# Lag products two groups ahead in four banks, the last three groups turned on TensorE, all w_glu loads in one round

## The diff under test

`lags(ct)` writes all eight products into the banks 4 to 7 at once, where one ScalarE copy and one VectorE addition take them, and it runs a group further ahead. The modulation row moves to bank 1 and behind `y_all`. Groups 5, 6 and 7 of the gelu's output are no longer stored to DRAM and read back: `v_turn` multiplies them by shifted identity columns (`pick`), 64 products a group, summed in banks 6 and 7, and `v_out` copies these into `vgT`. All four w_glu loads are issued in the fifth round. The waits follow. The diff, with most unchanged lines left out:

```diff
--- before.py
+++ after.py
...
+        pick = wkqs[:, 2048:3968].rearrange("p (s x) -> p s x", x=240)
+        lagv = psall[0:16, 2048:4096].rearrange("p (g x) -> p g x", g=8)
...
             def t_in(ct):
-                sp.wait_ge(m_trc, 6 * ct + 6)
-                sp.wait_ge(m_K, 4 * ct + 4)
+                sp.wait_ge(m_trc, 3 * ct + 1)
+                sp.wait_ge(m_K, ct + 1)
...
+            t_in(1)
...
-                if ct < 7:
-                    t_in(ct + 1)
...
+                if ct < 6:
+                    t_in(ct + 2)
...
-                if ct == 6:
-                    sp.wait_ge(m_vw, 128 * 6)
-                    sp.wait_ge(m_proj, 32)
-                    for c2 in range(6):
-                        sp.dma_start(out=vgT[:, c2, :], in_=vgd[c2].rearrange("g c s x -> (g c) (s x)")).then_inc(m_vr, 16)
-                if ct == 7:
-                    sp.wait_ge(m_vw, 128 * 7)
-                    sp.dma_start(out=vgT[:, 6, :], in_=vgd[6].rearrange("g c s x -> (g c) (s x)")).then_inc(t_w, 16)
-                sp.wait_ge(m_gelu, ct + 1)
-                for s in range(8):
-                    sp.dma_start(out=vgd[ct].rearrange("g c s x -> s c g x")[s], in_=vgsh[16 * s:16 * s + 16, :, :]).then_inc(m_vw, 16)
+                if ct < 5:
+                    sp.wait_ge(m_gelu, ct + 1)
+                    for s in range(8):
+                        sp.dma_start(out=vgd[ct].rearrange("g c s x -> s c g x")[s], in_=vgsh[16 * s:16 * s + 16, :, :]).then_inc(m_vw, 16)
+            sp.wait_ge(m_vw, 128 * 5)
+            sp.wait_ge(m_proj, 32)
+            for c2 in range(5):
+                sp.dma_start(out=vgT[:, c2, :], in_=vgd[c2].rearrange("g c s x -> (g c) (s x)")).then_inc(m_vr, 16)
...
-                for i in range(2 * ct - 8, 2 * ct - 6):
-                    if ct >= 4:
+                    for i in range(4):
...
+                    pool.wait_ge(m_proj, 28)
+                    pool.memset(wkqs[:, 2048:3968], 0.0).then_inc(m_pool, 1)
+                    pool.wait_ge(m_pool, 6)
+                    pool.tensor_copy(out=pick[:, :, 112:128], in_=ident.rearrange("p (s c) -> p s c", c=16)).then_inc(m_pool, 1)
...
+            pool.wait_ge(m_ur[1], 128 * 3)
...
             def g_out(ct):
...
-                    n = 6 * ct + hf2
+                    n = 3 * ct + 1 + hf2
...
-                    act.activation(out=G[:, 4 * hf2:4 * hf2 + 4, :, :].rearrange("p g h x -> p (g h x)"), in_=ps[4 + n % 2].bitcast(BF16),
+                    act.activation(out=G[:, 4 * hf2:4 * hf2 + 4, :, :].rearrange("p g h x -> p (g h x)"), in_=ps[4 + hf2].bitcast(BF16),
...
             def k_out(ct):
...
-                for j in range(4):
-                    n = 6 * ct + 2 + j
-                    act.wait_ge(m_tr, n + 1)
-                    act.activation(out=Kb[:, 2 * j:2 * j + 2, 16:256], in_=ps[4 + n % 2][0:16, :].rearrange("p (g x) -> p g x", g=2)[:, :, 16:256],
-                                   func=AF.Copy).then_inc(m_trc, 1)
+                act.wait_ge(m_tr, 3 * ct + 1)
+                act.activation(out=Kb[:, :, 16:256], in_=lagv[:, :, 16:256], func=AF.Copy).then_inc(m_trc, 1)
             def y_out(ct):
...
-                if ct > 0:
+                if ct > 5:
+                    act.wait_ge(m_tr, 24 + 2 * (ct - 5))
+                elif ct > 0:
...
+            def v_out(ct):
+                for hf2 in range(2):
+                    act.wait_ge(m_tr, 25 + 2 * (ct - 5) + hf2)
+                    act.activation(out=vgT[:, ct, 512 * hf2:512 * hf2 + 512], in_=ps[6 + hf2], func=AF.Copy).then_inc(m_trc, 1)
...
+            k_out(0)
...
-            k_out(0)
...
-            u_out(1, range(4))
+            u_out(1, range(3))
+            k_out(1)
+            u_out(1, range(3, 4))
...
-                    u_out(ct + 2, range(4))
-                if ct < 7:
-                    k_out(ct + 1)
+                    u_out(ct + 2, range(3))
+                    k_out(ct + 2)
+                    u_out(ct + 2, range(3, 4))
+                    g_out(ct + 2)
+                y_out(ct)
...
-                    g_out(ct + 2)
...
-                y_out(ct)
+                if ct >= 5:
+                    v_out(ct)
         def m_vec(dve):
...
-                    dve.wait_ge(m_K, 4 * ct)
+                    dve.wait_ge(m_K, ct)
...
-                for j in range(4):
-                    n = 6 * ct + 2 + j
-                    dve.wait_ge(m_trc, n + 1)
-                    dve.tensor_tensor(out=Kb[:, 2 * j:2 * j + 2, 0:16], in0=ps[4 + n % 2][0:16, :].rearrange("p (g x) -> p g x", g=2)[:, :, 0:16],
-                                      in1=Dd[:, 2 * j:2 * j + 2, :], op=ALU.add).then_inc(m_K, 1)
+                dve.wait_ge(m_trc, 3 * ct + 1)
+                dve.tensor_tensor(out=Kb[:, :, 0:16], in0=lagv[:, :, 0:16], in1=Dd[:], op=ALU.add).then_inc(m_K, 1)
             def scan(ct):
...
-            mod_row(dve, 12, 0)
+            lag0(1)
+            mod_row(dve, 12, 1)
...
-                if ct < 7:
-                    lag0(ct + 1)
-                if ct in MOD_ROUND:
-                    mod_row(dve, MOD_ROUND[ct], 0)
+                    lag0(ct + 2)
...
+                if ct in MOD_ROUND:
+                    mod_row(dve, MOD_ROUND[ct], 1)
         def glu_bank(n):
...
-                    if tc == 0 and ct == 2:
+                    if tc == 1 and ct == 2:
...
-                    if tc == 0 and ct - 3 in MOD_ROUND:
+                    if tc == 1 and ct - 3 in MOD_ROUND:
...
-            def bank_free(n):
-                if n >= 2:
-                    pe.wait_ge(m_trc, n - 1)
-                    ct, j = (n - 2) // 6, (n - 2) % 6
-                    if j >= 2:
-                        pe.wait_ge(m_K, 4 * ct + j - 1)
             def g_turn(ct):
+                pe.wait_ge(m_ld[ct % 3], M_LD0[ct % 3] + 16 * (ct // 3 + 1))
+                pe.wait_ge(m_trc, 3 * ct + 1)
+                pe.wait_ge(m_K, ct + 1)
...
-                    n = 6 * ct + hf2
-                    bank_free(n)
-                    pe.wait_ge(m_ld[ct % 3], M_LD0[ct % 3] + 16 * (ct // 3 + 1))
-                    out_ = ps[4 + n % 2].bitcast(BF16).rearrange("p (g h x) -> p g h x", g=4, h=2)
+                    out_ = ps[4 + hf2].bitcast(BF16).rearrange("p (g h x) -> p g h x", g=4, h=2)
...
             def lags(ct):
...
-                for j in range(4):
-                    n = 6 * ct + 2 + j
-                    bank_free(n)
-                    for k in range(2):
-                        g = 2 * j + k
-                        mm = pe.matmul(ps[4 + n % 2][0:16, 256 * k:256 * k + 256], lhsT=Bst[:, 8 * ct + g, :], rhs=ctab[ct % 3][:, g, 0:256], start=True, stop=True)
-                    mm.then_inc(m_tr, 1)
+                pe.wait_ge(m_ld[ct % 3], M_LD0[ct % 3] + 16 * (ct // 3 + 1))
+                if ct > 0:
+                    pe.wait_ge(m_trc, 3 * ct)
+                if ct >= 3:
+                    pe.wait_ge(m_gelu, ct - 2)
+                for g in range(8):
+                    mm = pe.matmul(lagv[:, g, :], lhsT=Bst[:, 8 * ct + g, :], rhs=ctab[ct % 3][:, g, 0:256], start=True, stop=True)
+                mm.then_inc(m_tr, 1)
             def v_in(ct):
...
-                pe.wait_ge(m_trc, 6 * ct + 2)
+                pe.wait_ge(m_trc, 3 * ct + 3)
...
             def y_all(ct):
...
-                if ct > 0:
+                if ct > 5:
+                    pe.wait_ge(m_trc, 24 + 2 * (ct - 5))
+                elif ct > 0:
...
+            def v_turn(ct):
+                pe.wait_ge(m_gelu, ct + 1)
+                pe.wait_ge(m_pool, 7)
+                for s in range(8):
+                    for g in range(8):
+                        mm = pe.matmul(psall[:, 3072 + 128 * s:3200 + 128 * s], lhsT=pick[:, s, 112 - 16 * g:240 - 16 * g], rhs=vgsh[:, g, :],
+                                       start=(g == 0), stop=(g == 7))
+                    if s % 4 == 3:
+                        mm.then_inc(m_tr, 1)
             def mod(n, ct):
-                pe.wait_ge(m_uT, 2 * (4 * ct + 3))
-                mod_products(pe, n, 0)
+                pe.wait_ge(m_uT, 8 * ct + 8)
+                mod_products(pe, n, 1)
...
+            lags(0)
...
-            lags(0)
-            u_proj(1, range(4))
+            u_proj(1, range(3))
+            lags(1)
+            u_proj(1, range(3, 4))
...
+                lags(ct + 2)
...
-                lags(ct + 1)
+                g_turn(ct + 2)
+                y_all(ct)
...
-                g_turn(ct + 2)
-                y_all(ct)
-            lags(7)
-            y_all(6)
-            v_in(7)
+            v_turn(5)
...
-            pe.wait_ge(m_vr, 96)
+            pe.wait_ge(m_vr, 80)
...
-                glu_part(pe, n, range(6))
-            pe.wait_ge(m_trc, 48)
-            pe.wait_ge(m_K, 32)
+                glu_part(pe, n, range(5))
+            v_in(7)
+            y_all(6)
+            pe.wait_ge(m_trc, 26)
+            for n in range(2):
+                glu_part(pe, n, range(5, 6))
```

(16 more changed lines are left out.)

## The program it belongs to

```python
def s5_mixer(u, a_re, a_im, log_dt, b_re, b_im, c_re, c_im, d_skip, w_glu, b_glu):
    ...
    bu_re = jnp.einsum('bsgc,gpc->bsgp', uf, bb_re)
    bu_im = jnp.einsum('bsgc,gpc->bsgp', uf, bb_im)
    ...
    _, _, st_re, st_im = lax.associative_scan(combine, (ar_full, ai_full, bu_re, bu_im), axis=1)
    y = (jnp.einsum('bsgp,gcp->bsgc', st_re, c_re)
         - jnp.einsum('bsgp,gcp->bsgc', st_im, c_im))
    y = y + d_skip.astype(f32).reshape(SSM_GROUPS, SSM_GROUP) * uf
    y = y.reshape(bsz, s, SSM_WIDTH)
    vg = jax.nn.gelu(y)
    out = vg * jax.nn.sigmoid(vg @ w_glu.astype(f32) + b_glu.astype(f32))
    return out.astype(u.dtype)

def reference(...):
        h = rmsnorm(x, g_mix[l]) * (1.0 + sc1) + sh1
        proj = h @ w_in[l]
        ...
        y_ssm = s5_mixer(u, ...)
        y_att = dilated_attention(q, k, v, positions)
        y = jnp.concatenate([rmsnorm(y_ssm, g_ssm_out[l]), rmsnorm(y_att, g_attn_out[l])], axis=-1)
        x = x + gt1 * (y @ w_out[l])
        ...
        f = (jax.nn.silu(h @ w_gate[l]) * (h @ w_up[l])) @ w_down[l]
        x = x + gt2 * f
```

## The kernel as it stood

| | before |
| --- | --- |
| time, median of 3 runs | 2136.06 us (2132.28 to 2377.17) |
| the profiled execution's own time | 2145.46 us |
| span, slowest core (core 2) | 2143.9 us |
| span, all cores | 2107.7 to 2143.9 us |
| TensorE busy | 1804.7 us (84%) |
| VectorE, ScalarE, GpSimd busy | 846.7, 594.6, 356.9 us |
| first and last matmul of u_proj (L1309) | 762.06, 954.73 us |
| scan of group 7 starts on DVE | 974.86 us |
| read of groups 0 to 5 (vgT) issued by SP | 978.27 us |
| busy TensorE, granted clock, DMA share, 760 to 975 us | 168.56 us, 0.90, 0.85 |
| the same, 975 to 1030 us | 23.07 us, 0.66, 0.84 |
| one 128x512 matmul of the w_glu product, median | 379 ns |

### Its profile

The page is one execution under the profiler, slowest core; times in us unless marked ns, Lnnn a source line. Parts: engine busy times, 40 slices in busy tenths (PEclk is TensorE's granted clock), DMA queues, the critical chain, the costliest instruction groups (busy, mean ns, idle before and its releaser), DMA issues.

```text
span 2143.9 us, 28810 instructions; the slowest of 8 cores (2107.7 to 2143.9 us)
## 1 busy us (share of the span) xinstructions
PE 1804.7 (84%) x10149; PEld 870.6 (41%) x10320; DVE 846.7 (39%) x1544; ACT 594.6 (28%) x995; POOL 356.9 (17%) x399
## 2 busy tenths in 40 slices
PE   2425889998989877873788699999999999999997
PEld 0103444554455533431334344444444444444443
DVE  7717837777885424642266411101110111022034
ACT  1106734554265632541533200000000000011012
POOL 1000032222133222230343300000000000101100
PEclk8657987889999988996799899999999999999999
DMA  9995398883486869978774397555555554734646
GB/s 192 174 167 176 99 130 126 127 128 66 99 128 95 107 145 166 170 147 160 180 179 118 86 144 97 75 72 74 74 78 79 79 79 89 167 85 58 98 64 158
DMA packets 268190, 253.79 MB, mean 118 GB/s; under 512 B 78064, under 2 KB 244464, under 8 KB 260368
## 3 DMA queue, kind: packets, MB, share of 16 engines
q0 software_dynamic: 211280, 154.42, 52.1%
q1 hardware_dynamic: 56768, 97.52, 16.0%
HBM read 358.09 MB, written 33.91 MB: 183 GB/s over the span
## 4 chain that ended last, share of the span: by engine, by line
PE 64%; DMA 10%; DVE 9%; issue 5%; SPq 5%; ACT 3%; POOL 1%; POOLq 1%; DVEq 0%; ACTq 0%
PE ps L1841 28%; PE ps L1845 14%; PE ps L842 5%; PE ps L1309 4%; DMA wbig<-w_mod 3%; PE ps L1665 3%; PE ps L174 2%; DMA yT<-xb 2%; SPq L345 2%; DVE yT L696 2%; SPq L357 1%; PE ps L832 1%; DMA vgd<-vgsh 1%; PE ps L881 1%; DVE Pt L775 1%
## 5 line engine op out<-in xcount | busy, mean ns | idle before, releaser
L1841 PE MATMUL ps<-yT,hT 128*128 128x512 bf16 x2759 | 607.4, 380 | 4.8 <-ACTq L141 1.8
L1841 PEld LDWEIGHTS ps<-yT,hT 128*128 128x128 bf16 x2816 | 276.1, 98 | 335.8 <-issue 5.3
L1780 DVE TENSOR_TENSOR actT<-ps,sg 128x512 bf16<-128x512 f32 x88 | 60.9, 692 | 554.3 <-PE ps L1841 554.3
L1845 PE MATMUL ps<-yT,actT 128*128 128x512 bf16 x974 | 215.9, 379 | 0.9
L1759 ACT ACTIVATE sg<-ps 128x512 f32<-128x512 f32 x88 | 52.5, 597 | 547.7 <-PE ps L1841 547.7
L842 PE MATMUL ps<-hT,wkqs 128*128 128x512 bf16 x752 | 186.8, 404 | 4.3 <-DVE mrow L182 1.9
L1845 PEld LDWEIGHTS ps<-yT,actT 128*128 128x128 bf16 x992 | 97.1, 98 | 117.0
L1309 PE MATMUL ps<-hT,wkqs 128*128 128x512 bf16 x496 | 114.2, 389 | 12.4 <-POOLq L141 10.6
L433 POOL TENSOR_TENSOR spare<-spare,sinT 128x512 f32<-128x512 f32 x48 | 61.0, 1271 | 375.7 <-ACT spare L504 375.7
L832 PE MATMUL ps<-wbig,hT 128*128 128x512 bf16 x499 | 115.5, 389 | 3.1 <-ACT V L488 2.1
L916 PE MATMUL ps<-hT 128*128 128x512 bf16 x126 | 47.5, 555 | 83.3 <-DMA hT<-w_mod 82.9
(11 more groups left out here) (309 smaller groups left out, 2364.8 us busy)
## 6 DMA issues: line engine op xcount, KB each, us to landing
wbig<-w_mod POOLq DMA_DIRECT2D x16, 2048.0 KB, 20.7
hT<-w_gate POOLq DMA_DIRECT2D x22, 1024.0 KB, 9.5
hT<-w_up POOLq DMA_DIRECT2D x22, 1024.0 KB, 13.9
hT<-w_mod POOLq DMA_DIRECT2D x8, 2048.0 KB, 33.9
yT<-w_down POOLq DMA_DIRECT2D x31, 512.0 KB, 7.2
wkqs<-w_in POOLq DMA_DIRECT2D x24, 512.0 KB, 13.4
cgd<-yT SPq DMA_DIRECT2D x64, 132.0 KB, 3.5
ctab<-cgd SPq DMA_DIRECT2D x8, 1056.0 KB, 10.3
```

The lines of the kernel that those rows point to most:

```text
L1780: dve.tensor_tensor(out=actT[:, f, hc * 512:(hc + 1) * 512], in0=ps[4 + n % 4], in1=sg[n % 2][:], op=ALU.mult).then_inc(f_act, 1)
L1841: mm = pe.matmul(ps[bank], lhsT=wt[:, kt, f2 * 128:(f2 + 1) * 128], rhs=h2T[:, kt, tsl], start=(kt == 0), stop=(kt == KT - 1))
L1845: return pe.matmul(ps[tt], lhsT=actT[:, 4 * fb + fi, tt * 128:(tt + 1) * 128], rhs=wdslot(11 * dc + fb)[:, fi, :], start=(fb == 0 and fi = ...
```

## Expected

TensorE was taken to pace the rounds, and a chain of waits through the DRAM turn to bound the stretch behind; later phases unchanged. Gains of 5 us in the rounds and 12 behind sum to 17 us: 2119 us, range 2100 to 2138.

## Measured

New time over old: 0.9886, so faster.

| | before | after |
| --- | --- | --- |
| time, median | 2136.06 us (3 runs) | 2113.58 us (2109.01 to 2115.53, 4 runs) |
| ratio | 1 | 0.9886, 95% interval 0.9859 to 0.9912 |
| the profiled execution's own time | 2145.46 us | 2109.01 us |
| span, slowest core | 2143.9 us | 2107.4 us |
| span, all cores | 2107.7 to 2143.9 us | 2087.5 to 2107.4 us |

The kernel became faster by 1.14% (0.88 to 1.41%), 24 us of 2136. Some executions of this program on eight cores are disturbed and some per cent longer, in the kernel before one of 2377.17 us and, in a fourth run that the table leaves out, one of 2255.97 (the median of all four is 2196.01 us); the ratios here leave them out, the medians do not.

The account below looks back on a forecast made before the run.

Parts of the forecast that it names:

- the rounds: State-space rounds, TensorE setting the pace at about 20 us each: 11 us of holes removed, 6 given back, net gain 5 us.
- the tail: Behind the rounds, to the gating step: without the DRAM turn TensorE finishes about 1010 instead of 1020; 12 us gained in all.
- the end of v_in of group 7: Behind the rounds: v_in stands behind the five-group read and ten products, put at 984 us; scan's start before was 974.86.
- the stores of group 6: Behind the rounds: issued at 981.22, they hold the gelu of group 7 for 32.48 us, until 1009.44; all that goes.
- 11 us of holes: In the rounds: four banks and one copy remove about 1.9 us of TensorE waits a round, some 11 us over six.
- waits for the table: In the rounds: lags need their table about 11.5 us after y_all, it lands after 8.3 to 17.4; 6 us given back.
- the hole of 0.74 us: In the rounds: each set of lag products waits 0.74 us for ScalarE, besides 1.17 us for VectorE, having only two banks.
- the chain: Behind the rounds: waits run through the DRAM turn, group 6 stores, gelu of group 7, its stores and read, until 1020.
- The rival: Tables and five-group read land late, 5 us wait in each of five rounds, v_in(7) after 1000: about 2150 us; no chance given.

## Review

### Why the prediction was right or wrong

**The main cause.** From the start of the last projection product to the first sigmoid on the w_glu product the kernel took 67.5 us before and 49.4 after, and for the rounds ahead of it 187.2 and 182.6 (medians of eight cores, one profile each); that is 22.7 of the measured 24 us. No part does it alone: the TensorE turn alone gave 0.5%, the lags ahead alone nothing (ratio 1.0011), both together 0.87%, all with the w_glu loads moved 1.14%. The turn takes away the stores and reads that stood beside the w_out loads: before, the stores of one group landed 24.33 us after their issue, and 2.3 to 3.0 us after it in a run that held the loads back. The lags running ahead bring the Toeplitz DMAs, and behind them the read of the five stored groups, the chunk input of group 7 (v_in) and the w_out loads forward. Without the turn the w_out loads then stand beside the whole read of the stored groups (it landed 24.37 us after its last issue, about 12 before), and the gain is lost; without the lags the turn waits for a read that stands behind 19 us of DMA issues. The lags are not the only cure for that: with the turn alone and its read put ahead of the last Toeplitz DMAs in SyncE's queue the ratio was 0.991, the same as with the turn and the lags (0.9913). Whether that kernel with all w_glu loads in one round would reach the whole change was not run.

**Direction and size.** Forecast were 2119 us, 17 us less than before, with 2100 to 2138 as the range; measured were 2113.58 us, inside, and a ratio that means 24 us less. The direction was right, the sum was too small by three tenths of the gain.

**The step that was mis-sized: the tail, 12 us forecast, 18.1 measured.** The forecast put the end of v_in of group 7 at 984 us, 29 us after the last projection product; it came 24.6 us after. The read it waits for was issued 8 us after that product (11 forecast) and was complete 8 to 10 us after its last issue, against 11 to 14 before, where the w_out loads were issued beside it (980.20 us); now they come when it has landed (959.23 us). From v_in to the last products the forecast had 26 us and the trace 23. The w_glu move, which the forecast gave no term, is worth some 4 us of this: with the loads split again the stretch took 53.3 us, and TensorE waited 12.2 to 13.2 us there for the last w_glu load, instead of 8.1 to 9.7 for the read.

**A wait read too large.** The forecast let the stores of group 6 hold the gelu of group 7 for 32.48 us. That is ScalarE's whole idle time; for the first part of it the products that the gelu reads were not there yet. With the w_out loads held back, and so the stores quick, the gelu came 10.9 us after the last step of the scan instead of 25.2: the stores were worth about 14 us.

**The rounds: 5 us forecast, 4.6 measured, but not by the forecast's terms.** It had 11 us of holes removed and 6 us given back to waits for the table. Over the rounds, as a mean of the eight cores, TensorE stood 9.5 us before for the copies that free banks 4 and 5 (8.0 of them for lag products, where the forecast had 11) and 2.4 after; the hole of 0.74 us came in one or two rounds only, not in each. The table was never waited for after (0.5 us before): it landed in 7.1 to 11.7 us instead of 8.3 to 17.4. What gave most of the gain back were other waits: for the turned u of a group 8.3 us instead of 5.2, and for ScalarE's copy of u 3.3 us instead of 0.1, 2.2 of it where that copy is queued behind a gelu that waits for stores. These terms leave 1.3 us. Another 2 us come from the one wait for the weights of the modulation row (9.4 us before, 7.3 after), which was 9.8 us with the lags ahead alone and so is not shown to be the change's. Nor is 4.6 us firm: over the eight cores the rounds take 177 to 193 us before, and in the kernels with these rounds the medians are 182.6 to 186.1, in those with the old ones 185.4 to 187.2, 2 us or so between the groups. That the sum of this stage came out is luck.

**What the forecast took for the cause.** It held that the turn through DRAM was the chain and that its removal would bring the tail's gain. The chain was right, but the turn alone brought 7.5 us of the tail's 18.1. The forecast put v_in of group 7 behind the five-group read, but did not see that the read comes early only because the lags run ahead, which makes the two parts one as long as the order of the queue stays. The rival, slower at about 2150 us through late tables and a late read, did not come about: v_in of group 7 ended 24.6 us behind the last projection product, and the tables were early.

**What it missed.** At the end of the stage every engine empties its own pipeline (`drain`) and waits for the others. GpSimd's drain ended 1.4 us after the second w_out load had landed, here 25 to 27 us after its issue. Before, that was hidden: the loads were out at 980.97 us and the stage ended at 1016.5, 35 us later, held by the stores of group 7. After, the two come out nearly level (on two of eight cores GpSimd is the last), so a further gain in the turn would have met this wall. The forecast lost nothing by it here, but with the turn alone and its read put first it held TensorE idle for 6.70 us and took some 3 to 5 us of an expected gain.

### What to carry to other kernels

Before a DMA is taken off a path, look at what stands beside it in the same 16 engines and what its release lets start earlier: here, with the lags alone, a prefetch that moved forward stood beside the read that the next products needed, and nothing was gained. Two parts of a change that look separate can be one when they meet in a queue that is served in order, so measure each alone and both, and try a plain reordering of that queue. And a stage end that gathers all engines is a wait for the slowest queue, not for the slowest computation: a prefetch issued in front of it is on the path until its data has landed.

### What the runs showed of the hardware

- GpSimd's drain waits for the data of the loads it issued. After GpSimd had issued two loads of 2 MB, its arrival at the stage end took 26.58, 26.52 and 27.20 us in three kernels, starting at 973, 997 and 956 us. The second of these loads landed 25.2, 25.1 and 25.8 us after its issue. Over the eight kernels and eight cores each, the drain ended 1.39 or 1.40 us after that landing every time, while the time from the issue to the end of the drain went from 23.2 to 35.5 us.
- Small stores beside large loads. Eight stores of 32 KB in packets under 512 B landed 22.7 to 24.9 us after the last issue while two 2 MB loads ran, and 2.3 to 3.0 us after it when these were held back. The size of the packets is no cost of that order by itself. The Trainium skill, "DMA: Bandwidth & Descriptors", section "Why small descriptors are slow (HBM only)", counts 27% overhead for a 256-byte descriptor, which agrees with a store that is quick when alone. Its section "SWDGE vs HWDGE vs iDMA" says that each DMA engine takes turns between its queues; the 24.33 us of one core are in line with short packets taking turns with long ones, but no run here separates that from the sheer load.
- TensorE's clock. The granted clock was 0.66 in the stretch with long idle behind the last round before (975 to 1030 us) and 0.83 in the shorter one after (941 to 990 us), so part of the tail's gain comes from products that run nearer to the full 2.4 GHz; how much was not separated. The same 64 turning products took 5.36 us at a granted clock of 0.68 and 3.73 us at 1.00, in one kernel.
